# Gate weights streamed one piece at a time through the output gate's place, with a new order of the first products and a new dealing of tiles

### Which function is being tuned?

```python
def _layer(x, c, pos, ret_state, k_buf, v_buf, norm_g, w_ada, b_ada, w_in, sink, w_out):
    mod = jax.nn.silu(c) @ w_ada + b_ada
    shift, scale, gate = jnp.split(mod[:, None, :], 3, axis=-1)
    h = _rmsnorm(x, norm_g) * (1.0 + scale) + shift
    rq, rk, rv, rg, aq, ak, av, ag = _in_proj(h, w_in)
    rq = _rope(rq.astype(jnp.float32), pos)
    rk = _rope(rk.astype(jnp.float32), pos) * (RET_DK ** -0.5)
    ...
    r_out = _head_norm(r_out).reshape(B, L, RET_WIDTH).astype(x.dtype) * jax.nn.silu(rg)
    ...
    a_out = a_out * jax.nn.silu(ag)
    y = jnp.concatenate([r_out, a_out], axis=-1) @ w_out
    x = x + gate * y
    return x, r_state, new_k, new_v
```

### Which lines change?

The gate pieces go one after another into one place, the two rows that later hold the output gate and `final_g`; each is loaded when the products of the one before are done. A piece's products use one of the two banks for transposes, and VectorE adds them to a sum in SBUF that starts as the bias. `final_g` and the sample's old keys and values are loaded at the end of the gate. A product without a step stands ahead of every G, and what is left of the gate is put ahead of the first `rg` product instead of `aq`. The order of the first steps is now the same on all cores, with the preparation of the second weight block between the two halves of the first product; core 0 takes `rk` and `rv` tile by tile. The tiles are dealt anew, and the sample moves from core 5 to core 3. Waits for `q_row`, which the gate no longer uses, are gone.

```diff
-OWN = [8, 6, 5, 4, 3, 2, 2, 2]
-SAMPLE_CORE = 5
+OWN = [8, 6, 5, 3, 3, 3, 2, 2]
+SAMPLE_CORE = 3
...
-LATE = 7
+LATE = 4
...
-LATE_LOADS = 1 + 3 + 1
+LATE_LOADS = 1 + 1 + 1
...
-    TURNED = ("kT", "qT", "rT", "akT", "aqT", "pT", "pv", "aT", "V")
+    TURNED = ("G", "kT", "qT", "rT", "akT", "aqT", "pT", "pv", "aT", "V")
...
-        gate = [("G", r) for r in range(GATE_PIECES)] + [("GT", 0)]
+        gate = [x for r in range(GATE_PIECES) for x in (None, ("G", r))] + [("GT", 0)]
...
+        gates_of_now = [x for x in gate if x is not None]
...
-            elif gate:
-                put(*gate.pop(0))
+            elif gate and gate.pop(0) is not None:
+                put(*gates_of_now.pop(0))
...
+            if block == "rg":
+                while gates_of_now:
+                    put(*(late or gates_of_now).pop(0))
+                gate.clear()
             if block in ("o0", "o1"):
                 need(("rT", key[1]), ("aT", key[1]))
             else:
-                while block == "aq" and gate:
-                    put(*(late or gate).pop(0))
                 while ("L", self.h_of(key)) not in self.nth:
                     go_on_preparing()
             self.weight_of[block, key] = weight
-            first = "D" not in self.count
+            nth_dense = self.count["D"]
             self.first_dense_of_weight.setdefault(weight, (block, key))
             put("D", (block, key))
-            for step in between_first if first else ():
+            for step in between.get(nth_dense, ()):
                 put(*step)
             short_steps()
             put("E", (block, key))
...
-            for step in behind_first if first else ():
-                put(*step)
...
-        if self.prefix:
-            between_first = (("S", 1), ("V", 1), ("W", 4), ("W", 5), ("P", 1), ("Wl", 4), ("Wl", 5), ("W", 6), ("W", 7), ("L", 1))
-            behind_first = (("Wl", 6), ("Wl", 7))
-        else:
-            between_first = (("S", 1), ("V", 1), ("P", 1), ("L", 1))
-            behind_first = (("W", 4), ("W", 5), ("W", 6), ("W", 7))
+        between = {0: (("S", 1), ("V", 1), ("W", 4), ("W", 5), ("P", 1), ("Wl", 4), ("Wl", 5), ("W", 6), ("W", 7), ("S", 2),
+                       ("Wl", 6), ("Wl", 7), ("L", 1)), 1: (("V", 2),)}
         prepare = [x for m in range(2, M) for x in (("V", m), ("P", m), ("L", m), ("S", m + 2)) if x[1] < M]
-        prepare[0:4] = [("S", 2), ("V", 2), ("P", 2), ("S", 3), ("L", 2), ("S", 4)]
+        prepare[0:4] = [("S", 3), ("P", 2), ("L", 2), ("S", 4)]
...
-                products[:6] = [(block, j) for some in (group[:2], group[2:]) for block in BLOCKS[:2] for j in some]
+                products[:6] = [(block, j) for j in group for block in BLOCKS[:2]]
...
-        out_gate = sb("out_gate", [P, D])
-        fin_g = sb("fin_g", [P, D])
+        late_rows = sb("late_rows", [P, 2 * D])
+        out_gate, fin_g = late_rows[:, 0:D], late_rows[:, D:2 * D]
...
-        old_kt = sb("old_kt", [P, P])
-        old_v = sb("old_v", [P, P])
+        gate_sum = sb("gate_sum", [P, GATE_COLS])
+        old_kt, old_v = gate_sum[:, 0:P], gate_sum[:, P:2 * P]
...
-                sp.dma_start(gate_buffers[r % len(gate_buffers)].rearrange("p (k n) -> p k n", k=2),
+                sp.dma_start(late_rows[:, :].rearrange("p (k n) -> p k n", k=2),
                              w_ada[2 * r * P:2 * (r + 1) * P, 2 * D:3 * D].rearrange("(k p) n -> p k n", p=P)
-                             ).then_inc(gate_loaded[r % len(gate_buffers)], 16)
+                             ).then_inc(gate_loaded, 16)
...
-                            sp.wait_ge(ada_used, ADA_PIECES)
-                            load_gate_piece(key - 1)
+                            sp.wait_ge(ssq_done, 2)
+                            sp.dma_start(gate_sum[:, :], gate_bias_tab).then_inc(gate_bias_loaded, 16)
+                            load_gate_piece(0)
...
-                        if key + len(gate_buffers) < GATE_PIECES:
+                        if key + 1 < GATE_PIECES:
 
                             sp.wait_ge(gate_used, key + 1)
-                            load_gate_piece(key + len(gate_buffers))
+                            load_gate_piece(key + 1)
...
-                        sp.wait_ge(gate_rows, 1)
+                        sp.wait_ge(*tr_used(plan, "G", GATE_PIECES - 1))
                         for j in range(ADA_GROUPS):
-                            sp.dma_start(gate_dram[:, j * GATE_COLS:(j + 1) * GATE_COLS], q_row[32 * j:32 * j + 2, 0:GATE_COLS]
+                            sp.dma_start(gate_dram[:, j * GATE_COLS:(j + 1) * GATE_COLS], gate_sum[32 * j:32 * j + 2, :]
                                          ).then_inc(gate_stored, 16)
+                        sp.dma_start(fin_g, final_g.partition_broadcast(P)).then_inc(fin_g_loaded, 16)
                         sp.wait_ge(gate_stored, 16 * ADA_GROUPS)
+                        if plan.core == SAMPLE_CORE:
+                            sp.dma_start(old_kt, cache_kt).then_inc(old_loaded, 16)
+                            sp.dma_start(old_v, cache_v).then_inc(old_loaded, 16)
...
-                    elif kind == "GT":
-                        dve.wait_ge(gate_used, GATE_PIECES)
+                    elif kind == "G":
+                        if key:
+                            dve.wait_ge(*tr_used(plan, "G", key - 1))
+                        dve.wait_ge(gate_used, key + 1)
                         dve.wait_ge(gate_bias_loaded, 16)
-                        V.tensor_tensor(q_row[:, 0:GATE_COLS], gate_b[:, 0:GATE_COLS], gate_bias, ALU.add).then_inc(gate_rows, 1)
+                        V.tensor_tensor(gate_sum[:, :], gate_sum[:, :], tr_of(plan, kind, key)[:, 0:GATE_COLS], ALU.add
+                                        ).then_inc(tr_emptied[plan.turn[kind, key] % 2], 1)
...
-                        pe.wait_ge(gate_loaded[key % len(gate_buffers)], 16 * (key // len(gate_buffers) + 1))
+                        out = tr_bank_free(kind, key)
+                        pe.wait_ge(gate_loaded, 16 * (key + 1))
                         for half in range(2):
                             k = 2 * key + half
                             for j in range(ADA_GROUPS):
                                 at_col = half * D + j * GATE_COLS
-                                last = mm(gate_b[32 * j:32 * j + 32, 0:GATE_COLS], c_wide[:, k, :],
-                                          gate_buffers[key % len(gate_buffers)][:, at_col:at_col + GATE_COLS],
-                                          start=k == 0, stop=k == KC - 1, tile_position=(0, 32 * j))
+                                last = mm(out[32 * j:32 * j + 32, 0:GATE_COLS], c_wide[:, k, :],
+                                          late_rows[:, at_col:at_col + GATE_COLS],
+                                          start=half == 0, stop=half == 1, tile_position=(0, 32 * j))
```

More of the change, by code:

```diff
@@ L245, in dense @@
             short_steps()
-            if not first:
+            if nth_dense:
                 background()
@@ L393, in build_program @@
         mod_rows = q_row
-        gate_bias = q_row[:, KV:2 * KV]
         h_shift = piece(2 * KC).rearrange("p (k c) -> p k c", c=2)
@@ L406, in build_program @@
                         p_t[:, :, :, :].rearrange("p h k n -> p (h k n)")]
-        gate_buffers = ada_buffers[-3:]
         sample_gate = p_sb[:, 0:4, :].rearrange("p h n -> p (h n)")
@@ L412, in build_program @@
         qs_b, out_b, upd_b, pre_b = s_banks
-        mod_b, turned_b, gate_b = qs_b, upd_b, out_b
+        mod_b, turned_b = qs_b, upd_b
         cols_loaded, ident_loaded, vdec_loaded, late_loaded, consts_set, c_tanh, c_half, c_ready = (sem(n) for n in (
@@ L418, in build_program @@
         ada_loaded = [sem(f"ada{i}_loaded") for i in range(len(ada_buffers))]
[L419 to L424, removed]
+        wide_set, old_loaded, fin_g_loaded, ada_used, mod_rows_out, mod_turned, mod_set, sink_set = (sem(n) for n in (
+            "wide_set", "old_loaded", "fin_g_loaded", "ada_used", "mod_rows_out", "mod_turned", "mod_set", "sink_set"))
+        gate_loaded, gate_used, gate_bias_loaded, gate_stored, gate_ready, sample_gate_ready = (sem(n) for n in (
+            "gate_loaded", "gate_used", "gate_bias_loaded", "gate_stored", "gate_ready", "sample_gate_ready"))
         stage_loaded, direct_loaded = ([sem(f"{n}{i}_loaded") for i in range(2)] for n in ("stage", "direct"))
@@ L629, in program @@
                         if key < LATE_LOADS - 1:
-                            sp.wait_ge(ada_used, ADA_PIECES)
-                            load_gate_piece(key - 1)
+                            sp.wait_ge(ssq_done, 2)
+                            sp.dma_start(gate_sum[:, :], gate_bias_tab).then_inc(gate_bias_loaded, 16)
+                            load_gate_piece(0)
                             continue
                         sp.wait_ge(mod_turned, 1)
-                        sp.dma_start(gate_bias, gate_bias_tab).then_inc(gate_bias_loaded, 16)
```

(9 more changed lines are left out.)

### What does the profiler show before the change?

One profiled execution on the slowest core, in us unless ns is written; L12 is line 12 of the kernel. 1 busy time (PEld: TensorE's weight loads), 2 busy tenths in 40 slices (PEclk: granted clock), 3 DMA queues, 4 the chain that ended last, 5 costly groups with the idle time before them and its releaser, 6 DMA issues.

```text
span 574.9 us, 7602 instructions; the slowest of 8 cores (531.9 to 574.9 us)
## 1 busy us (share of the span) xinstructions
PE 516.6 (90%) x2804; PEld 420.8 (73%) x2804; DVE 336.4 (59%) x540; ACT 233.8 (41%) x465; POOL 30.5 (5%) x68
## 2 busy tenths in 40 slices
PE   1659796679999999999999999999999999799993
PEld 0117585557788878888888788888888897688882
DVE  0037552324867685778444496767656745786862
ACT  1035552324443538533234543155443333745411
POOL 1001110000000011010000000001001000000200
PEclk9999899779999999999999999999999999999998
DMA  7996399933404053652416140405236555334311
GB/s 222 344 341 213 117 278 323 265 105 136 147 0 148 2 182 125 227 184 81 160 54 230 63 147 2 147 0 191 72 149 220 165 185 200 89 132 148 109 64 52
DMA packets 20157, 86.47 MB, mean 150 GB/s; under 512 B 2184, under 2 KB 7184, under 8 KB 12944
## 3 DMA queue, kind: packets, MB, share of 16 engines
q1 hardware_dynamic: 20112, 85.90, 45.2%
HBM read 81.69 MB, written 4.20 MB: 149 GB/s over the span
## 4 chain that ended last, share of the span: by engine, by line
PE 70%; DMA 9%; issue 7%; ACT 5%; DVE 5%; POOL 2%; SPq 1%; DVEq 0%; ACTq 0%; POOLq 0%
PE bank L1220 26%; PE bank L1210 26%; DMA stage<-in_w_blocks 7%; PE bank L1336 5%; PE bank L1154 5%; PE bank L1319 3%; DMA rx<-in_w_ada 2%; ACT p_sb L847 2%; PE bank L1268 1%; PE bank L1279 1%; PE bank L1280 1%; ACT wh L801 1%; DVE wl L956 1%; PE bank L1255 1%; DVE p_sb L1080 1%
## 5 line engine op out<-in xcount | busy, mean ns | idle before, releaser
L956 DVE TENSOR_TENSOR wl<-stage,wh 128x1024 fp32r<-128x1024 f32 (+1 forms) x104 | 117.7, 1158 | 63.8 <-ACT wh L801 63.8
L801 ACT ACTIVATE wh<-stage 128x1024 fp32r<-128x1024 f32 (+1 forms) x104 | 100.1, 1003 | 67.9 <-DMA stage<-in_w_blocks 45.1
L1210 PE MATMUL bank<-wh,hh 128*128 128x512 f32 (+1 forms) x448 | 113.0, 396 | 6.0 <-ACT hh L795 4.5
L1220 PE MATMUL bank<-wh,hl 128*128 128x512 f32 (+1 forms) x448 | 105.1, 377 | 0.0
L1210 PEld LDWEIGHTS bank<-wh,hh 128*128 128x128 f32 x448 | 81.0, 197 | 25.1 <-issue 5.7
L1220 PEld LDWEIGHTS bank<-wh,hl 128*128 128x128 f32 x448 | 81.1, 191 | 15.8
L1220 PE MATMUL bank<-wl,hh 128*128 128x512 f32 (+1 forms) x224 | 61.0, 395 | 0.0
L1210 PE MATMUL bank<-wl,hh 128*128 128x512 f32 (+1 forms) x224 | 57.7, 380 | 0.0
L847 ACT ACTIVATE p_sb<-p_sb,small 128x256 f32<-128x256 f32 x64 | 31.6, 496 | 43.8 <-DVE small L1092 43.8
L1210 PEld LDWEIGHTS bank<-wl,hh 128*128 128x128 f32 x224 | 41.3, 192 | 8.2
L1220 PEld LDWEIGHTS bank<-wl,hh 128*128 128x128 f32 x224 | 38.5, 192 | 6.1 <-issue 0.7
(11 more groups left out here) (124 smaller groups left out, 594.3 us busy)
## 6 DMA issues: line engine op xcount, KB each, us to landing
stage<-in_w_blocks SPq DMA_DIRECT2D x46, 1024.0 KB, 5.1
x_t<-in_x_cols SPq DMA_DIRECT2D x8, 512.0 KB, 6.7
rx<-in_x_rows SPq DMA_DIRECT2D x8, 512.0 KB, 5.3
x_row<-in_x_rows SPq DMA_DIRECT2D x7, 512.0 KB, 5.7
out_y_own<-rx SPq DMA_DIRECT2D x7, 512.0 KB, 4.2
ret<-in_w_ada SPq DMA_DIRECT2D x3, 1024.0 KB, 12.4
rx<-in_w_ada SPq DMA_DIRECT2D x3, 1024.0 KB, 12.6
stage<-in_w_kv SPq DMA_DIRECT2D x6, 512.0 KB, 4.9
```

The costliest lines, as they stand in the source:

```text
L801: A(weight_quarter(wh, q), raw_quarter(q), ACT.Copy).then_inc(w_hi, 1)
L956: V.tensor_tensor(weight_quarter(wl, key), raw_quarter(key), weight_quarter(wh, key).bitcast(F32), ALU.subtract).then_inc(w_lo, 1)
L1210: mm(z_bank[d % 2][:, 0:n], a, b, start=i == 0, stop=False)
L1220: last = mm(z_bank[d % 2][:, 0:n], a, b, start=False, stop=i == half - 1)
```

### How long did it take before?

| what | value |
|---|---|
| time, median of 3 runs | 574.4 us (573.41 to 578.84) |
| profiled execution, its own time | 576.77 us |
| profiled execution, span of the slowest core (core 0) | 574.9 us |
| spans of the 8 cores | 531.9 to 574.9 us |
| PE busy on core 0 | 516.6 us (90%) |
| DVE, ACT busy on core 0 | 336.4 us (59%), 233.8 us (41%) |
| matmuls on core 0 | 2804 |
| HBM read by core 0 | 81.69 MB |

### Faster or slower?

The kernel now needs 1.4% less time.

The changed kernel takes 567.8 us (median) against 575.1 us before, timed beside it: a ratio of 0.9855 with a 95% interval of 0.9811 to 0.9898. The ratio is taken from the executions in which neither die was slowed by a lower granted clock, so it is not the quotient of the two medians (0.987). It is faster, by about 1.5%.

A forecast was written before the change was run, and what follows sets the result against it. Core 0 sets the end at 574.9 us, with a floor near 561.6 from core 7; removing 11.6 us of waits gives 563.3, 4 us coming back gives 567.3, so 567 us, range 560 to 575.

The forecast's parts named there:

- The two waits: Core 0, TensorE: 6.0 us for a bank behind a ScalarE copy and 5.6 us for the fourth gate piece, 11.6 in all.
- the sum: Core 0's end: 563.3 us if all 11.6 us of waits went, 567.3 with 4 us coming back.
- a third, 4 us, comes back as waits for the later pieces: Core 0's gate: pieces take 11.8 us to land, some asked for only two short products ahead; 4 us lost again.
- The floor of 561 to 562 us by cores 5 and 7: Core 7 keeps its tiles at 561.6 us; core 5, as core 4 of before plus two tiles, comes to 561.1.
- The new first order, put at nothing: The new order of the first steps was given no effect on the time.
- both leading cores had to get shorter: Core 0 ends at 574.9 us and core 5 at 571.5; the time falls only if both shorten.
- only the new dealing could shorten core 5: Core 5, second at 571.5 us, is taken care of by the new dealing, which brings it to 561.1.
- The other side: Strongest rival: the single place makes three pieces cost 5.6 us each, 16.8 in all, time 580 us; slower by over 1%: 0.09.

### Why was the prediction right, and which step failed?

The main cause of the gain, as predicted, is the gate loading on core 0, the longest core. At the start of its second attention scores core 0 is 11.5 us ahead (152.17 us before, 140.65 after). With the gate streaming and the old first order it was 12.6 us ahead and the kernel took 564.9 us; with the new order and dealing and the old gate it was 0.8 us ahead and the kernel took 578.0 us, no change against the kernel before. Core 5, at 571.5 us before, had to get shorter too; the order and the dealing see to that.

**The two waits.** The prediction named a wait of 6.0 us for a bank, ascribed to weight loads queued behind gate pieces, and one of 5.6 us for the fourth piece. Both readings held. Before, two gate pieces and the two halves of the next weight block landed one after another, at 92.4, 95.9, 98.7 and 101.6 us. When the old gate got a fourth buffer, so that nothing waited for a place, core 0 gained 7.3 us at that mark: the 5.6 us and some of the time at a granted clock of 0.53 after it. The clock was not in the sum. With only one piece ahead of the weights, the next quarter of them was ready 4.2 us earlier, and core 0 gained the other 4.2 us. The Trainium skill, "DMA: Bandwidth & Descriptors", section "Queues, rings and completion order", says that each DMA engine takes the descriptors of a ring in order; the trace before agrees, as these four loads landed in the order in which they were asked for, 2.8 to 3.6 us apart. Loads of weights of 1 MB took 10.5 us (median) to land from 60 to 130 us before and 6.2 us after.

**The step that failed: "a third, 4 us, comes back as waits for the later pieces".** Nothing came back that way; no gate piece is waited for on core 0 after the change. The landing time of 11.8 us, taken from before, was itself a result of the crowded queue; with one piece in flight it is 6.9 to 9.3 us, and the places of the steps leave 8.8 to 12.0 us for it. The fear had a real ground: with the empty products taken out, the first, third and fourth pieces were waited for 14.5 us in all, and core 0 took 578.3 us.

Core 0 gained 8.9 us where the prediction had 7.6, but from other terms. Of the 11.6 us of waits only 8.0 went, as 3.6 us of the wait behind the weights remain. Ahead of the mark another 3.5 us were gained that were not in the sum. Of these, 2.3 us are in the same matmuls, which from the end of the wait behind the weights to the mark took 43.2 us without the waits before and 40.9 after; the time at the lower clock behind the fourth piece is the larger part. A wait for split weights of 1.5 us became 0.5, as the first gate piece now fills part of it, and one of 0.25 us went. After the mark core 0 gives back 2.6 us: from there to the end it takes 574.9 - 152.17 = 422.7 us before and 566.0 - 140.65 = 425.4 after. So 11.6 - 3.6 + 3.5 - 2.6 = 8.9; that the errors nearly cancel is luck.

In the stretch behind the mark no wait differs, the clock does. Windows on core 0 before, over part of it:

```profile
460.00:500.00 40.00, 36.68 (x200) 30.52 (x199) 22.08 (x29) 19.70 (x41) 0.00 (x0) 1.00 0.46 156
500.00:520.00 20.00, 20.00 (x127) 17.13 (x126) 14.97 (x24) 10.28 (x26) 0.00 (x0) 1.00 0.36 121
```

and the nearly corresponding ones after:

```profile
450.00:490.00 40.00, 36.65 (x201) 30.99 (x200) 22.85 (x30) 19.61 (x40) 0.00 (x0) 0.97 0.47 159
490.00:510.00 20.00, 20.00 (x111) 16.77 (x111) 13.27 (x22) 9.13 (x24) 0.00 (x0) 0.90 0.33 107
```

The same 3.3 us of idle time stand in both first rows; after it the clock stayed at 1.00 in the one execution and fell in the other. What decides it stays open. Core 0 of the unchanged kernel took 571.0 to 579.0 us over 13 executions, so executions differ by more than this. But of the seven versions, each profiled once, the three that reach the mark at 151 to 155 us kept the clock and took 422.6 to 422.9 us from there, and the four that reach it at 139 to 145 us lost part of it and took 424.1 to 425.9. That the change costs 2.6 us here is therefore neither shown nor ruled out.

**The floor of 561 to 562 us by cores 5 and 7 was too high.** They came to 551.9 and 556.5 us. For core 5 the prediction took core 4 of before, 531.9 us, and added two tiles of history at 14.6 us. The larger part of its error of 9.2 us is the first term: with the old dealing put back core 4 has the tiles it had before, and took 524.9 us, 7.0 less. The rest is the price of a tile: two tiles from 524.9 to 551.9 us are 13.5 us each. That price is not one number: after the change cores 4 and 5, three tiles apart, differ by 31.2 us in the profiled execution, 10.4 a tile, and by up to 39.5 us in the others. The new first order, put at nothing, is what shortens the cores with a prefix: core 7 takes 556.5 us with it and 562.4 without. For core 0 it was worth nothing or less: it reaches the mark 1.1 us later with it, and the kernel without it took 564.9 us.

**The dealing.** That both leading cores had to get shorter was right; that only the new dealing could shorten core 5 was too strong. With the old dealing it came from 571.5 to 567.3 us, and the kernel took 569.3 us. What is left for the dealing is the 2.2 us by which core 5 was then behind core 0. Without the new order as well core 5 would probably have stayed near 570 us: core 7, whose tiles never change, took 561.6 us before and 562.4 with the streamed gate and the old order. This is an estimate; that version was not tried.

**The other side**, three waits of 5.6 us and 580 us, did not happen in this kernel. The version without the empty products came near it, with three waits of 4.0 to 6.0 us and 578.3 us on core 0, though one of the three was for the first piece, whose load waits for no other piece's place.

### What carries over to other kernels?

In this kernel a load that was needed late cost time because it was queued ahead of one that was needed early. Ask for such a load in pieces, and leave as much work between two pieces as one takes to land in the emptied queue (here 8.8 to 12.0 us for 6.9 to 9.3). A single buffer then beat three, and four as well (564.9 against 570.3 us, both with the old order and the new dealing), but only with that spacing; without it, core 0 took 578.3 us against 574.9 before. And compare when a releaser came, not how long the wait for it was: a wait also gets shorter when the waiter comes late.

### What was not expected of the hardware?

The granted clock after the same idle time of some 3.3 us fell in some executions and not in others: over the 40 us that hold it and the 20 us behind, it was 1.00 and 1.00 in the profiled executions of three versions, and 0.96 to 0.97 and then 0.91 to 0.99 in those of the other four (windows from 310 and 350 us behind the mark). One execution to the next moved core 0 of one kernel by up to 8 us. Core 1 was longer in the profiled execution with the streamed gate and the old order (544.2 us) than with the old gate and the old order (539.6 us), but over all executions the two overlap (538.1 to 544.2 against 537.8 to 541.5), so that it costs a core with a prefix anything is not shown.
